# An eight-core transformer block: where a recurrence scan, a clearing, a value tile's rounding and a weight cast stand in the order of work

## The diff under test

Four edits, all in the order in which engines run their lists; no operation is added or removed. First, in DVE's list the sweep of slot 1 comes right behind that slot's scan, no longer at the slot's end; sweeps in other slots stay. Second, DVE's clearing of three tiles goes from the start of slot 2 of the first chunk to the end of slot 4. Third, in slot 0 of the last chunk ACT casts the last value tile between the fourth and fifth of the eight casts of the memory rows, and DVE does its rest (behind one weight rest) ahead of the eight rests of the memory rows. Fourth, ACT casts the ninth up unit behind `base(2)` (formerly behind `base(4)`), and the tenth behind `base(4)`.

```diff
--- before.py
+++ after.py
@@ -1071,6 +1071,27 @@
 
             @block.scalar
             def _(act):
+
+                def cast_part(p):
+                    what, chunk, tile = p
+                    bank = passing_bank(p)
+                    if what == "m":
+                        act.wait_ge(W.used, tile + 1)
+                        nc.scalar.activation(kth[:, tile], bank[:, 0:MEM], ACT.Copy).then_inc(kv_hi, 1)
+                    else:
+                        act.wait_ge(projected, his[p])
+                    if what == "v":
+                        if chunk >= 2:
+                            act.wait_ge(applied, upto((chunk - 2) * SLOTS + SLOTS - 1))
+                        nc.scalar.activation(vs[chunk % 2][:, tile, :, 0], bank.rearrange("p (h d) -> p h d", d=HD), ACT.Copy)\
+                            .then_inc(part_hi, 1)
+                    elif what == "x":
+                        if chunk >= 2:
+                            act.wait_ge(tapped, (CONV - 1) * (LT * (chunk - 2) + tile + 1))
+                        nc.scalar.activation(xr[:, chunk % 2, tile, CONV - 1:CONV - 1 + CH], bank[:, 0:CH], ACT.Copy)\
+                            .then_inc(part_hi, 1)
+                    elif what == "k":
+                        round_keys(nc, B, tile, bank).then_inc(part_hi, 1)
                 nc.scalar.activation(ident_r[:, :], C["ident"][:, :], ACT.Copy)
 
                 def halo_queries():
@@ -1129,6 +1150,8 @@
                             else:
                                 act.wait_ge(projected, his[(LAST[0], c - 1, LAST[1])])
                             nc.scalar.activation(hi[:, k], x[:, k], ACT.Copy, scale=column(C, gain(c), k)).then_inc(h_hi, 1)
+                            if c == NC and k == KD // 2 - 1:
+                                cast_part(part(g))
                     if (it, s) == (NC - 1, 0):
                         gates(g)
                     if (it, s) == (0, 0):
@@ -1154,26 +1177,8 @@
                     if s:
                         gates(g)
                     p = part(g)
-                    if p:
-                        what, chunk, tile = p
-                        bank = passing_bank(p)
-                        if what == "m":
-                            act.wait_ge(W.used, tile + 1)
-                            nc.scalar.activation(kth[:, tile], bank[:, 0:MEM], ACT.Copy).then_inc(kv_hi, 1)
-                        else:
-                            act.wait_ge(projected, his[p])
-                        if what == "v":
-                            if chunk >= 2:
-                                act.wait_ge(applied, upto((chunk - 2) * SLOTS + SLOTS - 1))
-                            nc.scalar.activation(vs[chunk % 2][:, tile, :, 0], bank.rearrange("p (h d) -> p h d", d=HD), ACT.Copy)\
-                                .then_inc(part_hi, 1)
-                        elif what == "x":
-                            if chunk >= 2:
-                                act.wait_ge(tapped, (CONV - 1) * (LT * (chunk - 2) + tile + 1))
-                            nc.scalar.activation(xr[:, chunk % 2, tile, CONV - 1:CONV - 1 + CH], bank[:, 0:CH], ACT.Copy)\
-                                .then_inc(part_hi, 1)
-                        elif what == "k":
-                            round_keys(nc, B, tile, bank).then_inc(part_hi, 1)
+                    if p and (it, s) != (NC - 1, 0):
+                        cast_part(p)
                     p = recur(g, 0)
                     if p:
                         c, m = p
@@ -1226,6 +1231,25 @@
                     nc.vector.scalar_tensor_tensor(out=lo[:, k], in0=x[:, k], scalar=column(C, "mix_pre", k),
                                                    in1=f32(hi[:, k]), op0=ALU.mult, op1=ALU.subtract).then_inc(first_lo, 1)
 
+                def rest_part(p):
+                    what, chunk, tile = p
+                    dve.wait_ge(part_hi, his[p])
+                    bank = passing_bank(p)
+                    if what == "v":
+                        nc.vector.tensor_tensor(vs[chunk % 2][:, tile, :, 1], bank.rearrange("p (h d) -> p h d", d=HD),
+                                                f32(vs[chunk % 2][:, tile, :, 0]), ALU.subtract).then_inc(part_lo, 1)
+                    else:
+                        rest_keys(nc, B, tile, bank).then_inc(part_lo, 1)
+
+                def sweep(c):
+                    n = width(c)
+                    dve.wait_ge(fed, c + 1)
+                    for m in range(LT):
+                        nc.vector.tensor_tensor_scan(th[:, m, 0:n], r[:, m, 0:n], u[:, m, 0:n], 0.0, ALU.mult, ALU.add)\
+                            .then_inc(swept, 1)
+                    dve.wait_ge(swept, LT * c)
+                    nc.vector.tensor_copy(B["usum"][:, :, NC - 1 - c:NC - c], th[:, :, n - 1:n]).then_inc(recurred, 1)
+
                 def bracket(c):
                     dve.wait_ge(squares, c + 1)
                     nc.vector.scalar_tensor_tensor(out=th[:, :, 0:width(c)], in0=sqr[:, :, 0:width(c)], scalar=1.0,
@@ -1233,16 +1257,15 @@
 
                 for g in range(len(slots)):
                     it, s = slots[g]
+                    if (it, s) == (NC - 1, 0):
+                        W.lo(dve, 1)
+                        rest_part(part(g))
                     if s == 0 and 0 < it < NC:
                         c = it + 1
                         for k in range(KD):
                             dve.wait_ge(h_hi, KD * (c - 2) + k + 1)
                             nc.vector.scalar_tensor_tensor(out=lo[:, k], in0=x[:, k], scalar=column(C, gain(c), k),
                                                            in1=f32(hi[:, k]), op0=ALU.mult, op1=ALU.subtract).then_inc(h_lo, 1)
-                        if c == NC:
-                            W.lo(dve, 1)
-                    if (it, s) == (0, 2):
-                        clear()
                     if has_unit(g):
                         n, q = rows(g)
                         dve.wait_ge(left_out, upto(g))
@@ -1252,6 +1275,8 @@
                         flat = lambda t: t[0:n, 0:q].rearrange("p q k -> p (q k)")[:, ::-1]
                         nc.vector.tensor_tensor_scan(flat(stick[:, g % 2]), flat(leave[:, g % 2]), flat(start), 1.0, ALU.mult, ALU.add)\
                             .then_inc(scanned, 1)
+                    if s == 1 and chunk_at(SWEPT, g):
+                        sweep(chunk_at(SWEPT, g))
                     if it < NC and chunk_at(DECAYED, g) is not None:
                         bracket(chunk_at(DECAYED, g))
                     p = part(g)
@@ -1259,15 +1284,8 @@
                         dve.wait_ge(kv_hi, p[2] + 1)
                         nc.vector.tensor_tensor(ktl[:, p[2]], passing_bank(p)[:, 0:MEM], f32(kth[:, p[2]]), ALU.subtract)\
                             .then_inc(kv_lo, 1)
-                    elif p and p[0] != "x":
-                        what, chunk, tile = p
-                        dve.wait_ge(part_hi, his[p])
-                        bank = passing_bank(p)
-                        if what == "v":
-                            nc.vector.tensor_tensor(vs[chunk % 2][:, tile, :, 1], bank.rearrange("p (h d) -> p h d", d=HD),
-                                                    f32(vs[chunk % 2][:, tile, :, 0]), ALU.subtract).then_inc(part_lo, 1)
-                        else:
-                            rest_keys(nc, B, tile, bank).then_inc(part_lo, 1)
+                    elif p and p[0] != "x" and (it, s) != (NC - 1, 0):
+                        rest_part(p)
                     b = due(g, 1)
                     if b is not None:
                         n, q = rows(b)
@@ -1301,15 +1319,10 @@
                             nc.vector.scalar_tensor_tensor(out=xc[:, m, 0:n], in0=xr[:, c % 2, m, j:j + n],
                                                            scalar=column(C, "lru_cw", j * LT + m), in1=xc[:, m, 0:n],
                                                            op0=ALU.mult, op1=ALU.add).then_inc(tapped, 1)
-                    c = chunk_at(SWEPT, g)
-                    if c:
-                        n = width(c)
-                        dve.wait_ge(fed, c + 1)
-                        for m in range(LT):
-                            nc.vector.tensor_tensor_scan(th[:, m, 0:n], r[:, m, 0:n], u[:, m, 0:n], 0.0, ALU.mult, ALU.add)\
-                                .then_inc(swept, 1)
-                        dve.wait_ge(swept, LT * c)
-                        nc.vector.tensor_copy(B["usum"][:, :, NC - 1 - c:NC - c], th[:, :, n - 1:n]).then_inc(recurred, 1)
+                    if (it, s) == (0, 4):
+                        clear()
+                    if s != 1 and chunk_at(SWEPT, g):
+                        sweep(chunk_at(SWEPT, g))
                     if prep(g, 7) not in (None, NC):
                         N.invert(dve, prep(g, 7) - 2)
                     if prep(g, 8) not in (None, NC):
@@ -1796,6 +1809,7 @@
                 F.hi(act, 6)
                 table(ACT.Gelu_apprx_tanh)
```

(3 more changed lines are left out.)

## What the kernel has to compute

```python
# stick-breaking attention, per block of queries
z = einsum(q, k) * scale
log_stay = where(mask, log_sigmoid(-z), 0)
tail = cumsum(log_stay, reverse) - log_stay
w = where(mask, exp(log_sigmoid(z) + tail), 0);  out = w @ v
# gated linear recurrence
r, i = sigmoid(xc @ w_a + b_a), sigmoid(xc @ w_x + b_x)
a = exp(-8 * r * softplus(-lam));  h[t] = a[t] * h[t-1] + sqrt(1 - a*a) * i * xc
# memory keys and values
k, v = split(rmsnorm(mem) @ w_kv)
# feed-forward net: 22 pairs of up units of 128 columns
z = causal_dwconv(h @ w_up, conv_w, conv_b);  g, up = split(z)
y = (gelu(g) * up) @ w_down
```

## The kernel as it stood

| what | value |
|---|---|
| measured time, median of 3 (lowest to highest) | 864.88 us (839.62 to 875.28) |
| the profiled execution's own time | 841.6 us |
| its span on the slowest core (all cores) | 840.1 us (835.3 to 840.1) |
| PE matmul busy | 772.5 us, 92% |
| DVE busy | 572.2 us, 68% |
| ACT busy | 488.2 us, 58% |
| POOL busy | 337.5 us, 40% |

### Its profile

How to read it: one execution, slowest core, us unless ns; L and a number is a source line. 1 busy time by engine, 2 the same in 40 slices (tenths; PEclk the granted TensorE clock), 3 DMA queues, 4 the chain that set the end, 5 groups by cost and what they waited for, 6 DMA issues and landing times. The chain is left out here.

```text
span 840.1 us, 17940 instructions; the slowest of 8 cores (835.3 to 840.1 us)
## 1 busy us (share of the span) xinstructions
PE 772.5 (92%) x5678; PEld 724.6 (86%) x5678; DVE 572.2 (68%) x952; ACT 488.2 (58%) x903; POOL 337.5 (40%) x393
## 2 busy tenths in 40 slices
PE   4999899999999999999978998899979999999993
PEld 4997798889989798888867888788879999999993
DVE  5648467787887878888778767676666665566332
ACT  5684254766757584756767745464446666666330
POOL 0068352635436272635523200010206788886002
PEclk9999799999999999999989999999999999999997
DMA  8754201002010101001222365422374455676401
GB/s 250 233 142 110 77 1 51 2 1 77 1 51 2 51 1 52 2 12 41 76 76 76 127 181 172 125 86 92 93 242 135 158 178 182 193 225 219 139 1 50
DMA packets 33290, 83.67 MB, mean 100 GB/s; under 512 B 3488, under 2 KB 16928, under 8 KB 33200
## 3 DMA queue, kind: packets, MB, share of 16 engines
q1 hardware_dynamic: 32112, 81.47, 31.8%
q0 software_dynamic: 1088, 1.06, 0.7%
HBM read 79.36 MB, written 2.11 MB: 97 GB/s over the span
## 5 line engine op out<-in xcount | busy, mean ns | idle before, releaser
L171 PE MATMUL PS<-blk_h_hi,all_res_whi 128*128 128x258 f32 x480 | 140.2, 292 | 12.7 <-DVE blk_h_lo L1517 9.2
L173 PE MATMUL PS<-blk_h_hi,all_res_wlo 128*128 128x258 f32 x480 | 137.4, 286 | 0.0
L172 PE MATMUL PS<-blk_h_lo,all_res_whi 128*128 128x258 f32 x480 | 137.3, 286 | 0.0
L1253 DVE TENSOR_TENSOR_SCAN sb_stick<-sb_leave,sb_start 128x514 f32<-128x514 f32 (+1 forms) x71 | 93.1, 1312 | 23.7 <-ACT sb_leave L1146 19.3
L171 PEld LDWEIGHTS PS<-blk_h_hi,all_res_whi 128*128 128x128 f32 x480 | 92.7, 193 | 15.9 <-issue 15.7
L1050 POOL COPY sb_left<-sb_stick 128x2 f32<-128x2 f32 (+1 forms) x71 | 13.1, 184 | 201.8 <-DVE sb_stick L1253 201.8
L172 PEld LDWEIGHTS PS<-blk_h_lo,all_res_whi 128*128 128x128 f32 x480 | 93.2, 194 | 0.2
L173 PEld LDWEIGHTS PS<-blk_h_hi,all_res_wlo 128*128 128x128 f32 x480 | 92.9, 194 | 0.0
L143 ACT ACTIVATE all_res_whi<-all_res_raw 128x1024 fp32r<-128x1024 f32 (+1 forms) x64 | 69.4, 1085 | 28.3 <-PE PS L173 27.6
L171 PE MATMUL PS<-all_h_h,all_res_kw_hi 128*128 128x256 f32 x256 | 74.8, 292 | 2.0 <-ACT sb_u L1096 1.2
L172 PE MATMUL PS<-all_h_h,all_res_kw_hi 128*128 128x256 f32 x256 | 72.4, 283 | 0.0
(11 more groups left out here) (335 smaller groups left out, 2540.1 us busy)
## 6 DMA issues: line engine op xcount, KB each, us to landing
all_res_raw_ffn<-w_up SPq DMA_DIRECT2D x26, 512.0 KB, 3.6
all_res_raw<-w_up SPq DMA_DIRECT2D x18, 512.0 KB, 3.7
all_res_raw<-w_kv SPq DMA_DIRECT2D x16, 512.0 KB, 3.5
all_x_x<-xT SPq DMA_DIRECT2D x7, 1024.0 KB, 7.3
all_res_raw_ffn<-w_down SPq DMA_DIRECT2D x10, 704.0 KB, 4.9
all_res_raw<-w_down SPq DMA_DIRECT2D x6, 704.0 KB, 5.4
all_res_raw<-w_out SPq DMA_DIRECT2D x8, 512.0 KB, 4.2
all_res_raw<-w_q SPq DMA_DIRECT2D x8, 512.0 KB, 3.5
```

Of the source, the lines that this page charges most:

```text
L171: nc.tensor.matmul(out, wh, xh, start=start, stop=False)
L172: nc.tensor.matmul(out, wh, xl, start=False, stop=False)
L173: return nc.tensor.matmul(out, wl, xh, start=False, stop=stop)
L1253: nc.vector.tensor_tensor_scan(flat(stick[:, g % 2]), flat(leave[:, g % 2]), flat(start), 1.0, ALU.mult, ALU.add)\
```

## Expected

PE, busy 92% of the span, was taken to bound the kernel nearly everywhere. Terms 5.2 + 0.5 + 0.6 + 3.6 = 9.9 us off 841.6 gave about 832 us, range 824 to 856.

## Timing with the edit

Faster: a run takes 1.2% less time than it did.

| | before | after |
|---|---|---|
| time, median of 4 executions (lowest to highest) | 852.25 us (839.43 to 875.28) | 829.09 us (828.25 to 830.21) |
| span of the profiled execution, all cores | 835.3 to 840.1 us | 825.0 to 826.7 us |
| mean granted clock of the cores | 0.975 to 0.982 | 0.982 to 0.983 |
| PE / DVE / ACT / POOL busy | 772.5 / 572.2 / 488.2 / 337.5 us | 767.4 / 573.8 / 487.5 / 340.9 us |

The ratio of like executions (two of before, at 839.43 and 839.62 us, and the four after) is 0.9877, 95% interval 0.9853 to 0.99: 1.2% less, about 10 us.

A forecast was written before the change was run, and what follows sets the result against it.

The forecast's parts named there:

- The sweep: In slot 1 of four chunks, sweep fills DVE's idle time, next scan some 1.5 us earlier; gain 5.2 us.
- The ninth up unit: Cast some 3 us earlier, the unit is ready in time; PE's idling and low clock go, 3.6 us.
- The value tile: PE waits 3.5 us for its rest; memory keys need all eight memory-row rests too, so about 0.6 us goes.
- The clearing: Stands ahead of PE's longest wait, 2.1 us; next scan also waits for POOL's start value, so gain 0.5 us.
- at its new place PE has slack: At the end of slot 4 of the first chunk, the moved clearing finds PE with slack; no size given.
- The strongest way to the other side: Early cast delays fourth base and DVE, sweep delays value rest; new PE stalls, low clock: 845 us; no own chance.

## Looking back

### Why the prediction was right, but for small steps

The forecast was 832 us, 9.9 us or 1.2% less than before; measured were 829.09 us, 1.2% less than the like executions of before (ratio 0.9877, 0.9853 to 0.99). TensorE (PE) was busy 92% of the span, and the change took away stalls of PE and some of its time at half clock. Each of the four terms can be told apart, by setting PE's n-th matmul after against its n-th before on two cores with like clock; there PE came 10.2 us earlier. Against the execution of 841.6 us that the forecast started from it was 12.5 us, as its slowest cores had run at half clock twice ahead of 106 us; one of these stretches the forecast should have counted, the other is no part of the change (see the clearing).

- **The sweep: forecast 5.2 us, measured 5.5.** This is the main cause of the outcome, more than half of it. In four chunks VectorE (DVE) idled 2.24 us for the value cast, and later did the sweep ahead of the scan that PE's next transpose hangs on. With the sweep in the idle time PE came 1.35 to 1.38 us earlier in each of the four chunks. With the sweep moved alone it was the same, 1.37 to 1.38. The sweep's copy, taken at 0.17 us, took 0.91 in its new place, so that the sweep filled the idle time with 0.07 us to spare. With the sweep moved forward, but only to behind the idle time, it was 0.11 us later a chunk and the kernel took what it had before (ratio 0.9994, 0.9984 to 1.0004). So it is the filled idle time, not the earlier sweep, that pays. Moved alone the sweep was worth less on many cores than the waits say: the median core took 3.8 us less, since some cores then ran longer at half clock between 530 and 630 us, for 2.2 us; with the clearing and the value tile moved too no profiled core did.
- **The ninth up unit: forecast 3.6 us, measured 3.5.** PE waited 1.8 us, and then ran 27 matmuls in 4.73 us at a granted clock of 0.64, where full clock takes 2.9. With these casts moved alone the kernel took 0.9956 of the time before, and the step in PE's list was 3.53 us. That the two are separate costs is shown by the kernel with only the sweep moved, which kept the wait: on one core a wait of 1.74 us was followed by 38 matmuls in 4.56 us at full clock, on another one of 1.72 us by 25 at 0.63. The same 35 matmuls took 7.7 us with both costs, 6.2 with the wait alone and 4.2 with neither: 1.5 us for the clock, 2.0 for the wait.
- **The value tile: forecast 0.6 us, measured 0.4 to 0.8.** PE waited 3.5 us for the value tile's rest, but the memory keys need the eight rests of the memory rows as well, and those now end the wait, at 2.7 us. The step was 0.40 us where both cores then ran 6.8 us at half clock, and 0.8 us where both ran 3.4. A long wait named for one releaser is worth only what lies between it and the next one.
- **The clearing: forecast 0.5 us, measured 0.3 on cores at full clock there, and about 1.8 on the slowest.** It takes 1.5 us of DVE ahead of the scan, but with it gone the scan waits 1.04 us for GpSimd's start value, so PE gained 0.49 us. The step "at its new place PE has slack" missed by a little: the clearing held back a later scan and with it a sum on GpSimd that PE then waited for, 0.21 us. What the forecast left out is the clock behind this wait: with the clearing at its old place 15 of 44 profiled cores ran 3.4 us at half clock at about 102 us, which cost 1.5 us, and with it moved none of 28. The slowest cores of before were among the 15. With only clearing and value tile moved the executions without a core at 0.81 took 838.46 us in the median, where before took 841.19.
- **The strongest way to the other side** was that the early cast would hold back the fourth base on ScalarE, and the sweep DVE's value rest, with new stalls behind. Neither came: counted from the first base, the fourth began 0.11 us later, the value rest began 3.44 us behind the scan before and after, and from the ninth unit to near the end PE lost nothing more (10.19 us ahead at 655 us, 10.23 at 812).

What the sum did not hold is the clock of single executions. The range ran up to 856 us because the times before were spread; the four executions after lay within 2 us, but in a later set the same changed kernel took 843.5 to 845.2 us in all of five executions, each with at least two cores at a mean clock of 0.95 or less; in the one with a trace two cores ran at 0.81 for some 160 us. In that set the kernel before took 854.0 to 854.8 us in executions of that kind, 10 us more. Which executions have it was not settled: on one chip the sweep alone had it in 9 of 10, the kernel before in 4 of 26 executions, which is hard to call chance, yet on the other chip before had it in 4 of 7, and the whole change in 0 of 4 in one set and 5 of 5 in another.

### What to carry to other kernels

Look at an engine that is off the path for the place where it idles for an input, and move work there that is ready and that now stands ahead of what the bounding engine waits for; moving it merely forward gains nothing. Price a wait by what takes over as its next releaser, and add what the clock behind it costs, which the granted clock of the next stretch shows. Look for it on every core: the clearing's wait brought the low clock on two of eight cores of before, and these two were the slowest. On eight cores compare, beside the slowest core, the cores alike in clock, and the n-th instruction of the bounding engine with the n-th: that told steps of 0.2 us, where the times of the clearing and the value tile moved alone had an interval of 0.9976 to 1.0028, over 4 us wide.

### What the runs showed of the hardware

The stretch at 0.81 was not expected. It hit two neighbouring cores, in some executions four or six, and where a trace shows it it ran some 160 us (from 487 us in one execution, from 41 us in another), and ended while the work went on as densely: the same core was at 1.00 from 205 to 400 us, with PE busy 194.75 of 195 us. It mostly cost 7 to 17 us of 830; a few executions lost more, two of them 70 us and over (905.01 and 910.03 us). It is neither of TensorE's two levels of 2.4 and 1.2 GHz, and in the profiled executions the other two cores of that die kept the full level. The Trainium skill, page "TensorE: Matmul & The Clock Gate", Part 1, tells of a peak-current limiter that takes a whole die to 13/16 of the clock once a third core runs dense matmuls, and holds it while the load lasts. The ratio agrees with the trace's 0.81. That it takes the whole die and stays does not agree with the traces, and the measurement decides; the execution of 910.03 us, which has no trace, may be such a case, as all four cores of one die had a mean clock of 0.80 to 0.82.

Waits alike in length are not alike in clock: with the sweep moved alone, behind a wait of 1.7 us one core stayed at full level (2.4 GHz) and another fell to half (1.2 GHz), with 0.63 as the mean of 4.56 us. Two cores of that execution, both free of 0.81, took 827.3 and 836.3 us with nearly the same waits of PE; ahead of 700 us the one spent 14 us at half clock and the other 34. Why a core gets the low clock behind a wait and another does not is not shown; it may be that small waits early in the kernel change what later ones cost.
